# Taking the end-weighted chunk input from the dt-weighted copy in SBUF, not from PSUM, in a Mamba-2 scan on VectorE

**Profiler page.** How to read it: one execution, slowest core, us unless ns; L and a number is a source line. 1 busy time by engine, 2 the same in 40 slices (tenths; PEclk the granted TensorE clock), 3 DMA queues, 4 the chain that set the end, 5 groups by cost and what they waited for, 6 DMA issues and landing times.

```text
span 1009.0 us, 18539 instructions
## 1 busy us (share of the span) xinstructions
PE 977.2 (97%) x7372; PEld 899.1 (89%) x7372; DVE 564.8 (56%) x1432; ACT 467.5 (46%) x819; POOL 360.7 (36%) x275
## 2 busy tenths in 40 slices
PE   9999999999999999999997999999999999999988
PEld 8998999889998999879987889998899988998867
DVE  4124421444224522356685677966789566996672
ACT  6435622464236612467444364344653445526553
POOL 2331233134232133125542335534354243443610
PEclk9999999999999999999997999999999999999999
DMA  6522223222224222112423714237242562417303
GB/s 201 193 67 67 80 84 112 83 104 84 84 70 144 84 84 90 44 22 51 141 88 87 230 43 160 84 107 212 62 141 85 149 190 78 133 57 209 98 11 100
DMA packets 144117, 106.35 MB, mean 105 GB/s; under 512 B 10258, under 2 KB 135364, under 8 KB 143840
## 3 DMA queue, kind: packets, MB, share of 16 engines
q1 hardware_dynamic: 117208, 92.25, 29.4%
q10 hardware_dynamic: 26824, 12.93, 4.8%
HBM read 92.44 MB, written 16.79 MB: 108 GB/s over the span
## 4 chain that ended last, share of the span: by engine, by line
PE 80%; DVE 12%; issue 4%; ACT 2%; DMA 1%; POOL 0%; ACTq 0%; SPq 0%; DVEq 0%; POOLq 0%
PE pp L1214 19%; PE pp L1216 19%; PE pp L1215 18%; PE pS L1330 3%; DVE cv L1926 2%; PE pS L1554 2%; PE pO L1376 1%; PE pO L1375 1%; PE pO L1547 1%; PE pO L1543 1%; PE pT_ L1533 1%; DVE z L2072 1%; DVE s_in L2175 1%; PE pO L1494 1%; DVE cv L1924 1%
## 5 line engine op out<-in xcount | busy, mean ns | idle before, releaser
L621 POOL TENSOR_TENSOR w_lo_buf<-w_raw_buf,w_hi_buf 128x512 fp32r<-128x512 f32 x214 | 286.4, 1369 | 490.5 <-ACT w_hi_buf L702 252.9
L1214 PE MATMUL pp<-h_hi,w_hi_buf 128*128 128x280 f32 (+1 forms) x1248 | 379.0, 304 | 3.7 <-DVE rb L1900 2.9
L1216 PE MATMUL pp<-h_hi,w_lo_buf 128*128 128x280 f32 (+1 forms) x1248 | 363.6, 291 | 0.0
L1215 PE MATMUL pp<-h_lo,w_hi_buf 128*128 128x280 f32 (+1 forms) x1248 | 362.9, 291 | 0.0
L1214 PEld LDWEIGHTS pp<-h_hi,w_hi_buf 128*128 128x128 f32 x1248 | 235.9, 189 | 14.7 <-issue 7.6
L1215 PEld LDWEIGHTS pp<-h_lo,w_hi_buf 128*128 128x128 f32 x1248 | 235.9, 189 | 4.6 <-issue 4.1
L1216 PEld LDWEIGHTS pp<-h_hi,w_lo_buf 128*128 128x128 f32 x1248 | 235.8, 189 | 0.0
L702 ACT ACTIVATE w_hi_buf<-w_raw_buf 128x2048 fp32r<-128x2048 f32 (+1 forms) x55 | 104.0, 1891 | 21.2 <-DMA w_raw_buf<-in_w_ssm_in 15.8
L1712 DVE TENSOR_TENSOR x<-x,pp 128x272 f32<-128x272 f32 (+3 forms) x128 | 56.4, 440 | 78.9 <-PE pp L1216 78.1
L1214 PE MATMUL pp<-og_hi,w_hi_buf 128*128 128x280 f32 (+2 forms) x256 | 75.5, 295 | 1.7 <-DVE og_lo L1833 1.1
L1216 PE MATMUL pp<-og_hi,w_lo_buf 128*128 128x280 f32 (+2 forms) x256 | 74.5, 291 | 0.0
(11 more groups left out here) (342 smaller groups left out, 1707.9 us busy)
## 6 DMA issues: line engine op xcount, KB each, us to landing
w_raw_buf<-in_w_attn_in SPq DMA_DIRECT2D x16, 1024.0 KB, 5.3
w_raw_buf<-in_w_ssm_in SPq DMA_DIRECT2D x16, 1024.0 KB, 5.5
w_raw_buf<-in_w_attn_out SPq DMA_DIRECT2D x8, 1024.0 KB, 5.1
s_in<-in_state_ssm SPq DMA_DIRECT2D x32, 256.0 KB, 3.9
out<-s_in SPq DMA_DIRECT2D x32, 256.0 KB, 3.0
seg<-a_scratch ACTq DMA_DIRECT2D x16, 512.0 KB, 4.6
w_raw_buf<-in_w_ssm_out SPq DMA_DIRECT2D x8, 1024.0 KB, 5.5
w_raw_buf<-in_w_attn_in SPq DMA_DIRECT2D x8, 512.0 KB, 6.0
```

Of the source, the lines that this page charges most:

```text
L621: ins = pool.tensor_tensor(low_buf(n)[:, piece], raw[n % RAW_SLOTS][:, piece], high_buf(n)[:, piece].bitcast(F32), ALU.subtract)
L1214: pe.matmul(dst, hi[:, k, cols], a_hi[:, k, tk], start=(k == 0), stop=False)
L1215: pe.matmul(dst, hi[:, k, cols], a_lo[:, k, tk], start=False, stop=False)
L1216: mm = pe.matmul(dst, lo[:, k, cols], a_hi[:, k, tk], start=False, stop=(k == depth - 1))
```

**Starting point.**

| what | value |
|---|---|
| time, median of 3 runs | 1010.08 us (1009.07 to 1011.67) |
| time of the profiled execution | 1011.67 us |
| its span in the profile | 1009.0 us |
| TensorE matmul busy | 977.2 us (97%) |
| VectorE busy | 564.8 us (56%) |
| ScalarE busy | 467.5 us (46%) |
| GpSimd busy | 360.7 us (36%) |
| window 574 to 596 us, in group 0: TensorE, VectorE, GpSimd busy | 20.44, 16.78, 7.78 us of 22.00 |
| xdt product (L2007), 16 of 128x512 | 10.9 us, 680 ns each |
| xw product (L2009), 16 of 128x512 | 10.9 us, 680 ns each |
| GpSimd weight split (L621) that starts at 627.91 us | four in 6.07 us |

**Reference program.**

```python
a_cum = jnp.cumsum(dtg * A.reshape(g, e).astype(f32), axis=2)
xdt = xg * dtg[..., None]
seg = a_cum[:, :, :, None] - a_cum[:, :, None, :]
decay = jnp.exp(jnp.where(causal, seg, -jnp.inf))
cb = jnp.einsum('bcign,bcjgn->bcijg', Cg, Bg)
y_diag = jnp.einsum('bcijg,bcijge,bcjgep->bcigep', cb, decay, xdt)
decay_to_end = jnp.exp(a_cum[:, :, -1:] - a_cum)
chunk_states = jnp.einsum('bcjgn,bcjge,bcjgep->bcgepn', Bg, decay_to_end, xdt)
```

**Patch.** For a chunk unit xw is now computed from xdt, which lies in SBUF, times wend, not from x in PSUM times wend with dt in it. xdt is therefore linked: xw waits for it. wend is no longer multiplied by dt, so the three products of group 0 go. For the sample unit a small product dtw of 32x8 is made in every group, linked, and its xw is still computed from PSUM.

```diff
@@ -311,6 +311,7 @@
         ealast = at("ealast", [P, 5, 32])
+        dtw = at("dtw", [SAMPLE, SSM_H])
         dec_s = at("dec_s", [P, 16, DEC_B])
@@ -1987,26 +1988,22 @@
                     dve.tensor_tensor(b_parts[64:96, :], pS[0:n, 0, P:2 * P], b_parts[0:32, :].bitcast(F32),
                                       ALU.subtract).then_inc(b_ready, 1)
-                    if g == 0:
-                        link(dve.tensor_tensor(wend[0:n, c, :], tok2[0:n, 0, c, :], wend[0:n, c, :], ALU.mult))
-                    link(dve.tensor_tensor(heads(xw[0:n, b, :], n), heads(pS[0:n, 1, :], n),
-                                           per_head(wend[0:n, c, hs], n), ALU.mult))
+                    link(dve.tensor_tensor(dtw[:, :], tok2[0:n, 0, c, hs], wend[0:n, c, hs], ALU.mult))
+                    link(dve.tensor_tensor(heads(xw[0:n, b, :], n), heads(pS[0:n, 1, :], n), per_head(dtw[:, :], n),
+                                           ALU.mult))
                     dve.tensor_copy(x_parts[64:96, :], xw[0:n, b, :])
                     link(dve.tensor_copy(x_parts[0:32, :], xw[0:n, b, :]))
                     dve.tensor_tensor(x_parts[32:64, :], xw[0:n, b, :], x_parts[0:32, :].bitcast(F32), ALU.subtract)
                     dve.tensor_tensor(cbm[0:n, b, 0:n], pS[0:n, 0, 0:n], mask, ALU.mult)
                     dve.tensor_tensor(heads(xdt[0:n, b, :], n), heads(pS[0:n, 1, :], n),
                                       per_head(tok2[0:n, 0, c, hs], n), ALU.mult).then_inc(xw_done, 1)
-                    if g == 0:
-                        dve.tensor_tensor(wend[:, 1:5, :], tok2[:, 0, 1:5, :], wend[:, 1:5, :], ALU.mult)
-                        link(dve.tensor_tensor(wend[0:16, 0, :], tok2[0:16, 0, 0, :], wend[0:16, 0, :], ALU.mult))
                     return
                 if c:
                     dve.tensor_tensor(cbm[0:n, b, 0:n], pS[0:n, 0, 0:n], mask, ALU.mult)
                 dve.tensor_copy(btok[0:n, b, :], pS[0:n, 0, P:2 * P])
-                dve.tensor_tensor(heads(xdt[0:n, b, :], n), heads(pS[0:n, 1, :], n),
-                                  per_head(tok2[0:n, 0, c, hs], n), ALU.mult)
-                dve.tensor_tensor(heads(xw[0:n, b, :], n), heads(pS[0:n, 1, :], n),
+                link(dve.tensor_tensor(heads(xdt[0:n, b, :], n), heads(pS[0:n, 1, :], n),
+                                       per_head(tok2[0:n, 0, c, hs], n), ALU.mult))
+                dve.tensor_tensor(heads(xw[0:n, b, :], n), heads(xdt[0:n, b, :], n),
                                   per_head(wend[0:n, c, hs], n), ALU.mult).then_inc(xw_done, 1)
```

**Effect.** New time over old: 1.0053, so slower.

| | before | after |
|---|---|---|
| time, median | 1009.58 us (1008.28 to 1011.67) | 1015.63 us (1014.35 to 1016.09) |
| profiled execution: time, span | 1011.67, 1009.0 us | 1013.84, 1011.5 us |
| TensorE matmul busy | 977.2 us | 975.2 us |
| VectorE busy | 564.8 us | 581.0 us |
| GpSimd busy | 360.7 us | 365.4 us |

The kernel became slower: the ratio is 1.0053, 95% interval 1.0039 to 1.0067, which is 5.3 us of 1009.6 (3.9 to 6.8). All 13 executions of after took 1013.71 to 1016.99 us, each longer than the longest of the four of before. The two profiled executions are only 2.5 us of span apart, but the one of after reached the sample unit of group 0 1.67 us earlier (541.22 against 542.89 us), in work that the change doesn't touch.

The account below looks back on a forecast made before the run. The prediction took mostly TensorE to bound the stretch (busy 20.44 of 22.00 us). Its terms, +0.6 us for the sample unit and +0.4 us for the link, made +1.0 us, to 1011.1 us, between 1008.8 and 1013.6 us.

Parts of the forecast that it names:

- The step that failed: In two units of each group, xw up to 1 us later, absorbed by 0.38 and 0.85 us of slack: 0 added.
- The sample unit's term: At a group's start, a small linked product TensorE waits for: about 0.2 us in three groups, +0.6 us.
- The link's term: In 20 chunk units xw waits for xdt and ends about 0.14 us later; mostly swallowed, +0.4 us in all.
- The two dropped products of group 0: One-off scalings in group 0, run when VectorE would be idle: dropping them worth about 0, at most about 0.5 us.
- The rival named: Collisions delay the state sum and GpSimd's next work by 0.5 us each, +4 us, 1015 us; slower had chance 0.17.
- eight collisions: xw with two SBUF operands meeting GpSimd's state decay in two units of each group; expected to add 0.

**Why the prediction was wrong.**

**The main cause.** The change makes the kernel 5.3 us slower (ratio 1.0053, 1.0039 to 1.0067) mainly because xw lost its PSUM operand. With both operands in SBUF, xw and GpSimd's operations hold each other up, and the time that GpSimd loses is passed on to VectorE's next operation with two SBUF operands, which TensorE waits for. With x in PSUM replaced by constants in SBUF as xw's operand in all chunks, and no new dependency, the kernel took 1012.26 us against 1009.80, ratio 1.0033 (1.0021 to 1.0044), so about 3.3 of the 5.3 us. With the new wait of xw for xdt alone it took 1010.13 us, ratio 1.0004 (0.9991 to 1.0016).

**The step that failed: the slack was to take the collisions, at a cost of 0.** The prediction saw that xw (the chunk input weighted for the chunk's end) would collide with GpSimd's state decay in two units of each group, and it weighed only how late VectorE would be: 0.38 us before the state sum and 0.85 us before the mask product were to absorb it. For VectorE's own delay that was right. With the SBUF operand in the first and last 128-token chunk of each group alone, xw of the last still grew from 0.68 to 1.50 us and the kernel took 1009.15 us, against 1010.38, ratio 0.9994 (0.9982 to 1.0005). What was left out is the other side of the collision. In the third 128-token chunk GpSimd's subtraction in seg, its next operation behind the state decay, grew from 1.90 to 2.35 us, ran into the mask product, made that 1.75 us long instead of 1.29, and TensorE's interval between two diagonal products, which wait for the mask product, went from 7.21 to 7.65 us (group 1; +1.6 us over the four groups). The slack before the mask product was no help, as it lies ahead of an operation that itself got longer.

**Collisions looked for in too few units.** The prediction compared xw with the state decay only. In the 16-token chunk GpSimd was splitting weights; four splits grew from 4.99 to 5.44 us, GpSimd's subtraction in seg behind them was late, and VectorE's add of y_start, which met it, went from 1.50 to 1.97 us. TensorE's interval over this chunk went from 11.36 to 11.85 us, likewise in three of the four groups, +1.5 us; in the last group it stayed (12.20 and 12.19 us). With the SBUF operand in this chunk and the third alone, eight operations in four groups, the kernel took 1013.34 us against 1010.38, ratio 1.0024 (1.0010 to 1.0039). In the second 128-token chunk it hangs on when a DMA lands whether the seg subtraction meets xw: in group 0 xw took 2.43 us, in group 1 the subtraction took 2.31, and in group 2 they took 0.69 and 1.90 us. TensorE's intervals to this chunk add up to 30.44 us before and 30.48 after, so it cost nothing.

**The sample unit's term was too small.** The small linked product that scales the weights of the sample tokens was put at 0.2 us in three groups, +0.6 us, from a product of group 0 that took 0.18 us (the prediction says 0.19). The 32x8 product also has two SBUF operands and at a group's start it ran beside a seg subtraction of GpSimd: 0.29 us in group 1, but 0.15 us in group 0, where GpSimd was idle. The stretch from b_parts to x_parts, in which it lies, grew by 0.32 to 0.34 us in each of three groups, +1.0 us. With this part alone the kernel took 1011.51 us against 1009.80, ratio 1.0014 (1.0000 to 1.0027).

**The link's term was about right.** The new wait of xw for xdt was the prediction's other cost. xw was to start 0.14 us later, with +0.4 us coming through in all. With the link alone the rows show xw 0.71 us behind xdt instead of 0.60, in group 1 an interval over the 16-token chunk longer by 0.03 us, and +0.4 us in the ratio, though its interval also holds zero: the size is not shown by the times. Behind an xw that is already stretched, the link added 0.13 us to that interval in group 1 (11.71 us with the SBUF operand alone, 11.84 with the link too). The two dropped products of group 0 gave nothing that shows, as was said.

**The rival named had the mechanism, and its number in part by luck.** The prediction's way to the other side was that all eight collisions delay the state sum and GpSimd's next work by 0.5 us each, +4 us, to 1015 us, and 1015.63 us was measured. Delayed GpSimd work is what the rows show, but of the eight collisions only the four in the third 128-token chunk cost time, 1.6 us; the four in the last cost none, as no seg subtraction follows there. The rest, 1.5 us, came from the 16-token chunk, which the rival did not name. It stood at a chance of 0.17 although its parts could be read before: in a place where GpSimd splits weights, two products of cv with both operands in SBUF took 3.57 us instead of about 1.7, and the seg subtraction of the third chunk ended at 714.19 us, 0.21 us past the start of the mask product at 713.98. There was no free stretch between the two for 0.45 us more.

**The sum from the two traces.** TensorE's waits for the diagonal product grew from 4.6 us (8) to 7.8 us (12), and those at the starts of groups 1 to 3 from 0.6 to 1.5 us: +4.1 us, beside 4.2 us by which the stretch of the profiled executions from group 0 on grew and 5.3 us (3.9 to 6.8) in the times. The wait at the start of group 0 grew by 0.8 us as well, but it does so in a kernel with that part unchanged, so it isn't counted. The parts timed alone, chunks 1.0031 and sample unit 1.0014, make 1.0045, inside the whole change's interval.

**What to carry to other kernels.**

Before moving an operand of a VectorE product from PSUM to SBUF, list what GpSimd does at that moment, and what it does next. In this kernel the pair of SBUF operands delayed GpSimd too, and the loss showed up at the next place where the two engines met. Slack between the moved operation and VectorE's next one absorbs VectorE's own delay only. Where a GpSimd operation already ends inside the VectorE operation that meets it, as the seg subtraction did here by 0.21 us, there is no slack for GpSimd's delay.

**What the runs showed of the hardware.**

- A 128x512 f32 product on VectorE took 0.68 us beside GpSimd with one operand in PSUM, and 1.38 to 1.52 us with both in SBUF when it started 0.07 to 0.21 us behind a GpSimd product of 1.04 us; beside an idle GpSimd it took 0.69 us with both in SBUF.
- Both engines lose, each in turn: the VectorE product waited for GpSimd's 1.04 us operation to end and then ran, and GpSimd's next operation, behind that product of 0.69 us, took 2.35 us instead of 1.90. In the rows of the whole change below, the one that started second was the one that grew: xw in group 0 behind a subtraction of 1.90 us, and the subtraction in group 1 behind an xw of 0.69 us. The Trainium skill (SBUF — State Buffer, section "Who interferes with whom") says that a VectorE instruction with at most one SBUF input, outside its two-port performance modes, does not contend with GpSimd. The trace agrees: before the change xw from PSUM took 0.67 to 0.68 us in every unit, with the state decay running beside it in two units of each group and weight splits in the 16-token chunk.
- Even a 32x8 product took 0.29 us instead of 0.15 when its two SBUF operands met a running GpSimd operation.

```profile
577.08 1.90 POOL L674 TENSOR_TENSOR seg<-seg,tok 128x1024 f32<-128x1024 f32 x1 [4.97 <-DMA seg<-a_scratch]
577.10 2.43 DVE L2006 TENSOR_TENSOR xw<-xdt,wend 128x512 f32<-128x512 f32 x1
...
701.02 0.69 DVE L2006 TENSOR_TENSOR xw<-xdt,wend 128x512 f32<-128x512 f32 x1
701.16 2.31 POOL L674 TENSOR_TENSOR seg<-seg,tok 128x1024 f32<-128x1024 f32 x1 [5.13 <-DMA seg<-a_scratch]
```
